# A decoder layer on eight cores: plain f32 weight blocks of 128 columns multiplied as four column tiles of 32

## The chip, the cores and the metric

The kernel is one program on the 8 cores of one Trainium2 chip. Each core computes 64 of the 512 positions of the output, with inputs of its own cut to its window; the cores do not talk to each other. The metric is the device time of the slowest core in microseconds, as a median of several executions.

## What is computed

One layer of a decoder with post-norm, for 512 positions of 1024 channels, all f32:

```
proj = x @ w_in                      # 7 parts of 1024 columns
u = causal_dwconv(lru_in, 4 taps) + b
h = rg_lru(u, w_rgate, w_igate, ...) # gates by 8 diagonal blocks of 128, linear scan
y_lru = (gelu(lru_gate) * h) @ w_lru_out
y_sc  = (sc_b * causal_dwconv(sc_c * sc_h, 3 taps)) @ w_sc_out
x = layer_norm(ALPHA*x + (sig(g_lru)*y_lru + sig(g_sc)*y_sc) @ w_mix_out)
q = x @ w_q ;  k, v = mem @ w_k, mem @ w_v        # 4 heads, 256 memory tokens
x = layer_norm(ALPHA*x + softmax(q k / 16) v @ w_xo)
gate = causal_dwconv(x @ w_ffn_gate, 3 taps) + b
x = layer_norm(ALPHA*x + (gelu(gate) * (x @ w_ffn_up)) @ w_ffn_down)
```

The recurrence (rg_lru) runs over all positions, so each core computes its input, its gates and its scan for its whole window of up to 512 positions; everything else needs the core's 64 positions and a few before them.

## The kernel before

The weights come as a stream of tiles of 128 x 1024 f32, two to a transfer of 1 MB, which SyncE issues into a ring of ten slots (later twelve). A slot is loaded again when TensorE has counted up `tile_done` for both of its tiles. A tile holds eight blocks of 128 x 128.

TensorE multiplies in two ways. Where many columns move (the input and the gates of the recurrence, 512 positions; the scores; the up and down projections of the FFN, where the weights are the moving side), weights and activations are split by ScalarE and VectorE into a high and a low part in f32r, and three products are summed: helper `three` (lines 537 to 539) and lines 724, 747 and 759. Where the core's own window moves, 100 columns (`WIN`; 64 of its own, the halo and padding), the operands stay plain f32, with no split, and the weight block is stationary. That is done in three places:

- `tile` (line 532): eight matmuls, one for each block of the tile, into one region of 128 partitions x 100 columns in PSUM. It is called for the six window tiles of each of the eight steps of the mixer, for the projections of `w_sc_out`, `w_lru_out`, `w_mix_out`, `w_q`, `w_v`, `w_xo` (by `project` and `project_to_norm`) and for the gate part of the FFN (`ffn_gate`).
- the folded norm in `project_to_norm` (line 638): two tiles, with `dev_gain` moving, 68 columns.
- the queries turned by `w_k` (line 660): eight tiles, two blocks to a region.

The order of TensorE's work is written out by hand. In the mixer each of eight steps c runs: the recurrence's input (24 f32r matmuls of 512 columns), three window tiles of the short convolution, three of the gates, and the recurrence's gates (six f32r matmuls). Then come the projections to the norm, attention, and six segments of the FFN, in which a gate tile, an up part, a down part and small turns (`ffn_up_turn`, line 735) alternate. Waits are carried by the instruction that needs them or, where there are two, by an instruction of their own (line 683 ahead of the product of the probabilities with the memory is such a one).

What is added to the program for one plain f32 block is one matmul; on the engine it is two pairs of a weight load (LDWEIGHTS, shown as PEld) and a matmul, as the counts in the profile show.

Of the kernel before, what the change touches and what calls it, by code (L numbers as in the profile page):

```python
# [28 lines left out]
P = 128  # L29
# [4 lines left out]
KC = D // P  # L34
# [10 lines left out]
WIN = 100  # L45
# [4 lines left out]
N68 = OWN + 4  # L50
# [107 lines left out]
B_Q, B_QT = (7, 3), (0, 4, 1, 2, 5, 6, 7, 3)  # L158
# [10 lines left out]
FOLD, B_FOLD = 2, (4, 7)  # L169
# [5 lines left out]

PREP_STEPS = 25
WARM = 18


def build(nc, xt, memt, memn, stream, gates, params, rows, masks, out):  # L180
    with ExitStack() as ctx:
# [25 lines left out]
        q, att, x2 = sco, gh, merged  # L207
# [37 lines left out]
        dev_gain = later.enter_context(nc.sbuf_tensor("dev_gain", [P, KC, N66 + 2], F32))  # L245
# [35 lines left out]
        ps = ctx.enter_context(nc.psum_tensor("ps", [P, 8, 512], F32))  # L281
# [162 lines left out]
        def loaded(kind, t):  # L444

            if (kind, t) in HEADS:
                return head_loaded[HEADS.index((kind, t))], 16
            slot, _, count = place(kind, t)
            return stream_loaded[slot], count
# [11 lines left out]
        def at_place(kind, t):  # L461
            slot, c0, _ = place(kind, t)
            return slot_of(slot)[:, c0:c0 + TW]
# [4 lines left out]
        def _(sp):  # L468
# [17 lines left out]
            def load_tile(kind, t):  # L486

                _, c0, _ = place(kind, t)
                sp.dma_start(at_place(kind, t), src[kind][t // CH][:, c0:c0 + TW]).then_inc(loaded(kind, t)[0], 16)  # L489
# [25 lines left out]
        def _(pe):  # L515
            mm = nc.tensor.matmul

            def block_of(n, b):
                return at_place("w", n)[:, b * P:(b + 1) * P]

            def arrived(n):

                if n == 1 or n % CH == 0 or n - 1 in LRU_TILES:
                    pe.wait_ge(*loaded("w", n))

            def tile(n, o, rhs, k_wait=None):

                arrived(n)
                for k in range(KC):
                    if k_wait:  # L530
                        k_wait(k)
                    last = mm(o, block_of(n, k), rhs[:, k, :], start=k == 0, stop=k == KC - 1)  # L532
                last.then_inc(tile_done, 1)

            def three(o, w, t, first, last):

                mm(o, w[0], t[0], start=first, stop=False)  # L537
                mm(o, w[0], t[1], start=False, stop=False)  # L538
                return mm(o, w[1], t[0], start=False, stop=last)  # L539

            def region(banks, c):
                b, i = banks[c // 4], c % 4
                return ps[:, b, i * WIN:(i + 1) * WIN]

            def project(n0, banks, rhs, k_wait=None):

                for c in range(KC):
                    tile(n0 + c, region(banks, c), rhs, k_wait if c == 0 else None)


            pe.wait_ge(ident_ready, 2)
            for _ in range(WARM):
                mm(ps[:, 7, 0:P], ident[:, :], ident[:, :], start=True, stop=True)


            def window_tiles(what, c):

                bank = (B_X if what == "short" else B_Y)[c % 2]
                if (what, c) == ("short", 0):
                    pe.wait_ge(xw_ready, len(X_PIECES))  # L560
                if c >= 2:

                    pe.wait_ge(*((x_read, c - 1) if what == "short" else (y_read, 3 * (c - 1))))
                for j in range(3):
                    tile(N_OF[what, c] + j, ps[:, bank, j * WIN:(j + 1) * WIN], xw)
# [32 lines left out]
            for c in range(KC):  # L598
                tile(N_LO + c, region(B_LO, c) if c < KC - 1 else ps[:, B_LO_LAST, 0:WIN], gh,
                     (lambda k: pe.wait_ge(gh_ready, 1)) if c == 0 else None)  # L600
# [4 lines left out]
            def sum_shift(i):  # L605
                pe.wait_ge(pre_ready, i + 1)
                mm(ps[:, B_SHIFT[i], 0:N66], ones_k[:, :], pre[:, 0, :], start=True, stop=True).then_inc(shift_done, 1)

            def sums(i, g):
                for what, t, ready, added, bank, done in ((0, dev, dev_ready, devsum_ready, B_MEAN[i], mean_done),  # L610
                                                          (1, sq, sq_ready, sqsum_ready, B_VAR[i], var_done)):
                    if g < LNG - 1:
                        pe.wait_ge(added, (LNG - 1) * i + g + 1)
                        mm(ps[:, bank, 0:N66], ones[:, :], part[:, what, g, :], start=g == 0, stop=False)  # L614
                    else:
                        pe.wait_ge(ready, LNG * i + g + 1)
                        mm(ps[:, bank, 0:N66], ones[:, :], t[:, KC - 1, :], start=False, stop=True).then_inc(done, 1)

            def project_to_norm(i, n0, banks, rhs, k_wait):

                for c in range(KC - 1):
                    tile(n0 + c, region(banks, c), rhs, k_wait if c == 0 else None)
                    if c == 4:
                        sum_shift(i)
                sums(i, 0)
                tile(n0 + KC - 1, ps[:, B_LAST[i], 0:WIN], rhs)
                sums(i, 1)
                pe.wait_ge(columns_ready, i + 1)
                pe.wait_ge(dg_ready, 2 * i + 2)
                for c in range(FOLD):  # L630
                    n = n0 + KC + c
                    arrived(n)
                    for k in range(KC):
                        if c == 0 and k == 2:
                            sums(i, 2)
                        if c == 0 and k == KC - 1:
                            pe.wait_ge(dg_last, i + 1)
                        last = mm(ps[:, B_FOLD[i], c * N68:(c + 1) * N68], block_of(n, k), dev_gain[:, k, :], start=k == 0,  # L638
                                  stop=k == KC - 1)
                    last.then_inc(tile_done, 1)  # L640

            def normed(i, k):
# [9 lines left out]
            for hd in range(NH):  # L652

                pe.wait_ge(*((q_ready, hd // 2 + 1) if hd else (unfolded, 1)))
                for half in range(2):
                    n = N_QT + 2 * hd + half
                    arrived(n)
                    for e in range(4):
                        for k in range(2):
                            last = mm(ps[:, B_QT[2 * hd + half], e * WIN:(e + 1) * WIN], block_of(n, 2 * e + k),  # L660
                                      q[:, 2 * hd + k, :], start=k == 0, stop=k == 1)
                    last.then_inc(tile_done, 1)


# [1 line left out]
            for g in range(NG):  # L666
# [3 lines left out]
                for e in range(KC):  # L670
                    last = three(ps[0:GR, B_S[g], 0:NM], (qt_hi[:, e, rows_g], qt_lo[:, e, rows_g]),
                                 (mt_hi[:, e, :], mt_lo[:, e, :]), e == 0, e == KC - 1)
                last.then_inc(scores_done, 1)
            for g in range(NG):
                pe.wait_ge(probs_ready, g + 1)
                for m in range(NM // P):
                    last = nc.tensor.transpose(ps[:, B_T[g], m * GR:(m + 1) * GR], probs[0:GR, g, m * P:(m + 1) * P],
                                               ident[0:GR, 0:GR])
# [5 lines left out]
            for e in range(KC):  # L684
                cols = slice(e * P, (e + 1) * P)
                for m in range(NM // P):
                    last = three(ps[:, B_Z[e], 0:ROWS], (mn_hi[:, m, cols], mn_lo[:, m, cols]), (pt_hi[:, m, :], pt_lo[:, m, :]),
                                 m == 0, m == NM // P - 1)
# [3 lines left out]
            for c in range(KC):  # L692
                hd = c // 2
                tile(N_V + c, region(B_ATT, c), z[:, :, hd * N66:hd * N66 + WIN],
                     (lambda k: pe.wait_ge(z_dve if k % 2 else z_act, k // 2 + 1)) if c == 0 else None)
            project_to_norm(1, N_XO, B_XO, att, lambda k: pe.wait_ge(att_ready, k // 4 + 1))


# [95 lines left out]
        def _(act):  # L794
# [109 lines left out]
            def layer_norm(i):  # L904

                for g, (k0, k1, *_) in enumerate(LN[i][2]):
                    act.wait_ge(dev_ready, LNG * i + g + 1)
                    fn(sq[:, k0:k1, :], dev[:, k0:k1, :], ACT.Square).then_inc(sq_ready, 1)
                act.wait_ge(mean_done, i + 1)
                fn(msq[:, :], ps[:, B_MEAN[i], 0:N66], ACT.Square).then_inc(msq_ready, 1)  # L910
                fn(mean[:, :], ps[:, B_MEAN[i], 0:N66], ACT.Copy).then_inc(mean_ready, 1)
                act.wait_ge(rinv_ready, i + 1)
                fn(rstd[:, :], rinv[:, :], ACT.Sqrt).then_inc(rstd_ready, 1)
                act.wait_ge(scaled_ready, i + 1)
                for k in range(4):
                    fn(LN[i][1][:, k, :], pre[:, k, :], ACT.Identity, scale=col(C_LN + 16 * i, k),
                       bias=col(C_LN + 16 * i + 8, k)).then_inc(norm0_ready, 1)
# [564 lines left out]
```

## Time and profile before

| | |
|---|---|
| median of 3 executions | 389.61 us (389.39 to 390.46) |
| span of the profiled execution, slowest core (2) | 387.4 us |
| spans of the eight cores in it | 381.7 to 387.4 us |
| TensorE busy, its weight loads | 369.6 us (95%), 350.0 us (90%) |
| VectorE, ScalarE, GpSimd busy | 204.4, 178.2, 12.8 us |
| DMA | 103.57 MB, mean 267 GB/s |

The profiled execution is read by its span, from the first to the last instruction on the slowest core; the runs' times are taken without a profile and are longer than the span by what lies around it. Engines: PE is TensorE's matmuls, PEld its weight loads, which overlap them; DVE is VectorE, ACT ScalarE, SP SyncE with a queue of DMAs. Durations of single matmuls overlap each other, so the pace of a stretch is its length by its count, not the mean duration. The chain of waits follows the work back from the last instruction to what released each piece.

### The profile page before, as it was taken

The numbers are of one execution on the slowest core, as the hardware profiler recorded it, in microseconds if no ns is written. First come the engines' busy times: TensorE is split into PE (matmuls) and PEld (weight loads), VectorE is DVE, ScalarE is ACT, GpSimd is POOL, SyncE is SP. The second block draws the span as 40 slices with busy tenths as digits, with TensorE's granted clock in tenths as the row PEclk, the third lists the DMA queues.
The fourth block names the chain that finished last, engine by engine and source line by source line (L and its number), as shares of the span: only waits on it lengthen the run. The fifth ranks groups of instructions, "written<-read, shape, count | busy, mean of one in ns | idle before, by whom it ended". The sixth has DMA issues, their size and how long they took to land.

```text
span 387.4 us, 6619 instructions; the slowest of 8 cores (381.7 to 387.4 us)
## 1 busy us (share of the span) xinstructions
PE 369.6 (95%) x2788; PEld 350.0 (90%) x2788; DVE 204.4 (53%) x353; ACT 178.2 (46%) x294; POOL 12.8 (3%) x43
## 2 busy tenths in 40 slices
PE   7796999999999999999999999799999999999993
PEld 7595999998989899999999999799999998999981
DVE  3434437474655647381126422201567787766885
ACT  3413656546373835440105321203247875676770
POOL 0140000000000000000002000000020000000000
PEclk9896999999999999999999999899999999999997
DMA  7999999997649494989099999939969999999701
GB/s 152 351 248 316 334 339 333 354 305 266 187 151 281 157 305 130 308 234 306 21 306 326 343 344 340 383 103 279 296 228 293 339 342 350 343 340 344 285 2 27
DMA packets 15485, 103.57 MB, mean 267 GB/s; under 512 B 1760, under 2 KB 1888, under 8 KB 3552
## 3 DMA queue, kind: packets, MB, share of 16 engines
q1 hardware_dynamic: 14704, 100.00, 79.1%
q10 hardware_dynamic: 752, 3.15, 3.0%
q8 instruction: 22, 0.36, 0.4%
q14 instruction: 7, 0.06, 0.1%
HBM read 102.88 MB, written 0.26 MB: 266 GB/s over the span
## 4 chain that ended last, share of the span: by engine, by line
PE 89%; DMA 6%; SPq 2%; DVE 1%; issue 0%; ACT 0%; DVEq 0%
PE ps L532 52%; DMA ring<-in_stream 6%; PE ps L537 6%; PE ps L724 6%; PE ps L538 6%; PE ps L539 6%; PE ps L747 5%; PE ps L660 4%; PE ps L638 2%; PE ps L735 1%; SPq L494 1%; PE ps L759 1%; PE ps L767 1%; SPq L489 0%; PE ps L614 0%; SPq L500 0%
## 5 line engine op out<-in xcount | busy, mean ns | idle before, releaser
L532 PE MATMUL ps<-act,ring 128*128 128x100 f32 x832 | 95.0, 275 | 0.0
L532 PEld LDWEIGHTS ps<-act,ring 128*128 128x128 f32 x832 | 94.1, 192 | 0.2
L532 PEld LDWEIGHTS ps<-xw,ring 128*128 128x128 f32 x768 | 88.7, 195 | 4.8 <-DMA ring<-in_stream 4.1
L532 PE MATMUL ps<-xw,ring 128*128 128x100 f32 x768 | 88.8, 278 | 3.9 <-DMA ring<-in_stream 3.9
L1052 DVE TENSOR_TENSOR w_lo<-ring,w_hi 128x1024 fp32r<-128x1024 f32 x42 | 48.7, 1220 | 24.7 <-ACT w_hi L832 24.7
L832 ACT ACTIVATE w_hi<-ring 128x1024 fp32r<-128x1024 f32 x42 | 41.0, 1044 | 1.3 <-issue 1.3
L537 PE MATMUL ps<-x_hi,lw_hi 128*128 128x512 f32 x64 | 25.9, 405 | 3.4 <-DVE x_lo L1052 2.1
L538 PE MATMUL ps<-x_lo,lw_hi 128*128 128x512 f32 x64 | 25.5, 399 | 0.0
L539 PE MATMUL ps<-x_hi,lw_lo 128*128 128x512 f32 x64 | 25.5, 399 | 0.0
L1089 DVE SCALAR_TENSOR_TENSOR u<-ps,par,u 128x511 f32<-128x511 f32 (+2 forms) x24 | 18.0, 749 | 14.2 <-ACT u L883 13.7
L1108 DVE TENSOR_SCALAR t_r<-t_r 128x512 f32<-128x512 f32 x8 | 3.4, 427 | 33.3 <-ACT t_r L854 33.3
L724 PE MATMUL ps<-w_hi,x_parts 128*128 128x512 f32 x48 | 19.3, 401 | 0.0
L724 PE MATMUL ps<-w_lo,x_parts 128*128 128x512 f32 x48 | 18.8, 391 | 0.0
L845 ACT ACTIVATE sq<-ps 128x66 f32<-128x66 f32 x8 | 1.8, 226 | 36.7 <-PE ps L532 36.7
L747 PE MATMUL ps<-w_hi,h_parts 128*128 128x256 f32 (+1 forms) x60 | 18.3, 328 | 0.0
L537 PEld LDWEIGHTS ps<-x_hi,lw_hi 128*128 128x128 f32 x64 | 12.3, 193 | 6.6 <-DVE x_lo L1052 2.5
L747 PE MATMUL ps<-w_lo,h_parts 128*128 128x256 f32 (+1 forms) x60 | 17.3, 318 | 0.0
L532 PE MATMUL ps<-act,more 128*128 128x100 f32 x128 | 15.1, 275 | 0.0
L539 PEld LDWEIGHTS ps<-x_hi,lw_lo 128*128 128x128 f32 x64 | 12.4, 194 | 2.7
L538 PEld LDWEIGHTS ps<-x_lo,lw_hi 128*128 128x128 f32 x64 | 12.4, 194 | 2.7
L532 PEld LDWEIGHTS ps<-act,more 128*128 128x128 f32 x128 | 14.7, 192 | 0.0
L532 PE MATMUL ps<-z,ring 128*128 128x100 f32 x128 | 14.4, 275 | 0.0
(210 smaller groups left out, 542.0 us busy)
## 6 DMA issues: line engine op xcount, KB each, us to landing
ring<-in_stream SPq DMA_DIRECT2D x82, 1024.0 KB, 15.0
more<-in_stream SPq DMA_DIRECT2D x9, 1024.0 KB, 15.7
ring<-in_xt SPq DMA_DIRECT2D x3, 512.0 KB, 9.7
ring<-in_stream SPq DMA_DIRECT2D x2, 512.0 KB, 8.0
ring<-in_gates SPq DMA_DIRECT2D x2, 512.0 KB, 22.4
mem_t<-in_memt ACTq DMA_DIRECT2D x1, 1024.0 KB, 11.4
mem_n<-in_memn ACTq DMA_DIRECT2D x1, 1024.0 KB, 17.5
mask<-in_masks ACTq DMA_DIRECT2D x1, 512.5 KB, 11.1
```

What stands on the lines that cost most here:

```text
L494: sp.dma_start(x_piece(i), xt[k0 // 4][:, c0:c0 + (k1 - k0) * S]).then_inc(x_loaded[i], 16)
L532: last = mm(o, block_of(n, k), rhs[:, k, :], start=k == 0, stop=k == KC - 1)
L537: mm(o, w[0], t[0], start=first, stop=False)
L538: mm(o, w[0], t[1], start=False, stop=False)
L539: return mm(o, w[1], t[0], start=False, stop=last)
L638: last = mm(ps[:, B_FOLD[i], c * N68:(c + 1) * N68], block_of(n, k), dev_gain[:, k, :], start=k == 0, stop=k == KC - 1)
L660: last = mm(ps[:, B_QT[2 * hd + half], e * WIN:(e + 1) * WIN], block_of(n, 2 * e + k), q[:, 2 * hd + k, :], start=k == 0, stop=k == 1)
L724: last = mm(ps[:, B_U[s % 2], :], x2_parts[:, 2 * j + i, :], w[:, i * HALF:(i + 1) * HALF], start=j == i == 0 and w is parts[0], stop=j == ...
L747: last = mm(ps[:, B_DN[i], 0:c1 - c0], h_parts[:, s % 2, j, :], w[:, c0:c1], start=s == j == 0 and w is parts[0], stop=False)
L832: fn(w_hi[:, w % WSL, :], arrived("w", n), ACT.Copy).then_inc(whi_ready, 1)
L1052: v.tensor_tensor(dst, raw, hi.bitcast(F32), ALU.subtract).then_inc(ready, 1)
L1089: tap = v.scalar_tensor_tensor(u[:, c % 2, k:S], ps[:, B_IN, 0:S - k], col(C_CW + 8 * k, c), u[:, c % 2, k:S], ALU.mult, ALU.add)
```

## The change

A new helper `columns` takes the place of the one matmul in `tile`, in the folded norm and in the turned queries. It issues four matmuls for a block: each has 32 of the block's 128 columns as its stationary side, all the moving columns, and writes 32 of the 128 output partitions. The built program gives these matmuls the array tile of 128 rows x 32 columns at column 0, 32, 64 and 96; all others keep the whole array. The moving operand, the accumulation over k, the places in PSUM, the waits and the counts of `tile_done` stay; the last of the four carries the count. The f32r products, the sums of the norms and the turns are as before.

```
--- before.py
+++ after.py
@@ -175,6 +175,9 @@
 
 PREP_STEPS = 25
 WARM = 18
+
+
+COLS = 32
 
 
 def build(nc, xt, memt, memn, stream, gates, params, rows, masks, out):
@@ -523,13 +526,19 @@
                 if n == 1 or n % CH == 0 or n - 1 in LRU_TILES:
                     pe.wait_ge(*loaded("w", n))
 
+            def columns(o, w, rhs, first, last):
+
+                for c in range(0, P, COLS):
+                    ins = mm(o[c:c + COLS], w[:, c:c + COLS], rhs, start=first, stop=last)
+                return ins
+
             def tile(n, o, rhs, k_wait=None):
 
                 arrived(n)
                 for k in range(KC):
                     if k_wait:
                         k_wait(k)
-                    last = mm(o, block_of(n, k), rhs[:, k, :], start=k == 0, stop=k == KC - 1)
+                    last = columns(o, block_of(n, k), rhs[:, k, :], k == 0, k == KC - 1)
                 last.then_inc(tile_done, 1)
 
             def three(o, w, t, first, last):
@@ -635,8 +644,8 @@
                             sums(i, 2)
                         if c == 0 and k == KC - 1:
                             pe.wait_ge(dg_last, i + 1)
-                        last = mm(ps[:, B_FOLD[i], c * N68:(c + 1) * N68], block_of(n, k), dev_gain[:, k, :], start=k == 0,
-                                  stop=k == KC - 1)
+                        last = columns(ps[:, B_FOLD[i], c * N68:(c + 1) * N68], block_of(n, k), dev_gain[:, k, :], k == 0,
+                                       k == KC - 1)
                     last.then_inc(tile_done, 1)
 
             def normed(i, k):
@@ -657,8 +666,8 @@
                     arrived(n)
                     for e in range(4):
                         for k in range(2):
-                            last = mm(ps[:, B_QT[2 * hd + half], e * WIN:(e + 1) * WIN], block_of(n, 2 * e + k),
-                                      q[:, 2 * hd + k, :], start=k == 0, stop=k == 1)
+                            last = columns(ps[:, B_QT[2 * hd + half], e * WIN:(e + 1) * WIN], block_of(n, 2 * e + k),
+                                           q[:, 2 * hd + k, :], k == 0, k == 1)
                     last.then_inc(tile_done, 1)
```

On TensorE the mixer's six window tiles of a step stand between the f32r matmuls of the recurrence (`x_hi`, `lw_hi` its input, `u_hi`, `gw_hi` its gates). Before:

```order
L538 MATMUL ps<-x_lo,lw_hi 128x512
L539 MATMUL ps<-x_hi,lw_lo 128x512
L532 MATMUL ps<-xw,ring 128x100 x48
L537 MATMUL ps<-u_hi,gw_hi 128x512
L538 MATMUL ps<-u_lo,gw_hi 128x512
```

And now:

```order
L547 MATMUL ps<-x_lo,lw_hi 128x512
L548 MATMUL ps<-x_hi,lw_lo 128x512
L532 MATMUL ps<-xw,ring 32x100 x192
L546 MATMUL ps<-u_hi,gw_hi 128x512
L547 MATMUL ps<-u_lo,gw_hi 128x512
```

Nothing moved; 48 matmuls with 128 output partitions became 192 with 32 (the helper's matmul stands in line 532 now, and the lines behind it are nine higher).

On TensorE from the two last projections ahead of the first norm to the turned queries (`ones_k`, `ones`: the norm's sums; `dev_gain`: the folded norm), before:

```order
L607 MATMUL ps<-pre,ones_k 128x66
L532 MATMUL ps<-act,ring 128x100 x16
L614 MATMUL ps<-part,ones 128x66 x2
L532 MATMUL ps<-act,ring 128x100 x8
L614 MATMUL ps<-part,ones 128x66 x2
L638 MATMUL ps<-dev_gain,ring 128x68 x2
L617 MATMUL ps<-dev,ones 128x66
L617 MATMUL ps<-sq,ones 128x66
L638 MATMUL ps<-dev_gain,ring 128x68 x14
L532 MATMUL ps<-act,ring 128x100 x32
```

And now:

```order
L616 MATMUL ps<-pre,ones_k 128x66
L532 MATMUL ps<-act,ring 32x100 x64
L623 MATMUL ps<-part,ones 128x66 x2
L532 MATMUL ps<-act,ring 32x100 x32
L623 MATMUL ps<-part,ones 128x66 x2
L532 MATMUL ps<-dev_gain,ring 32x68 x8
L626 MATMUL ps<-dev,ones 128x66
L626 MATMUL ps<-sq,ones 128x66
L532 MATMUL ps<-dev_gain,ring 32x68 x56
L532 MATMUL ps<-act,ring 32x100 x128
```

The order is the same; tiled matmuls and matmuls over the whole array alternate in short stretches here.

## Rows read from the trace of the kernel before

**Rows 1.** Cores: span and mean granted clock.

```profile
core 2: 387.4 us, clock 0.977
```

**Rows 2.** The page: busy us (share of the span) xinstructions; chain by engine and by line.

```profile
PE 369.6 (95%) x2788; PEld 350.0 (90%) x2788; DVE 204.4 (53%) x353; ACT 178.2 (46%) x294; POOL 12.8 (3%) x43
...
PE 89%; DMA 6%; SPq 2%; DVE 1%; issue 0%; ACT 0%; DVEq 0%
PE ps L532 52%; DMA ring<-in_stream 6%; PE ps L537 6%; PE ps L724 6%; PE ps L538 6%; PE ps L539 6%; PE ps L747 5%; PE ps L660 4%; PE ps L638 2%; PE ps L735 1%; SPq L494 1%; PE ps L759 1%; PE ps L767 1%; SPq L489 0%; PE ps L614 0%; SPq L500 
```

**Rows 3.** Chain of waits, pieces in order of time: start us, us, what.

```profile
9.77 22.82 DMA ring<-in_stream
32.63 3.74 PE ps L532 x16
...
36.84 0.43 PE ps L538
...
39.00 0.23 PE ps L538
...
44.23 10.69 PE ps L532 x96
...
161.61 37.49 PE ps L532 x336
...
296.36 0.86 PE ps L735 x8
```

**Rows 4.** Groups by line and shape, PE: xcount | busy us, mean ns | idle before us.

```profile
L532 PE MATMUL ps<-act,ring 128*128 128x100 f32 x832 | 95.0, 275 | 0.0
L532 PE MATMUL ps<-xw,ring 128*128 128x100 f32 x768 | 88.8, 278 | 3.9 <-DMA ring<-in_stream 3.9
...
L660 PE MATMUL ps<-act,more 128*128 128x100 f32 x32 | 3.7, 275 | 0.0
...
L774 PE MATMUL ps<-up,twice 128*64 128x512 f32 x2 | 1.1, 618 | 0.0
L774 PE MATMUL ps<-up,twice 128*64 128x256 f32 x4 | 1.0, 379 | 0.0
```

**Rows 5.** Groups by line and shape, weight loads (PEld).

```profile
L532 PEld LDWEIGHTS ps<-act,ring 128*128 128x128 f32 x832 | 94.1, 192 | 0.2
...
L537 PEld LDWEIGHTS ps<-mt_hi,qt_hi 128*88 128x88 f32 x24 | 3.7, 155 | 0.0
...
L767 PEld LDWEIGHTS ps<-ident,act 128*64 128x64 f32 x16 | 1.7, 136 | 0.7 <-issue 0.7
```

**Rows 6.** Timeline at line 683's wait: weight loads and matmuls of core 2, then core 0.

```profile
245.99 0.19 PEld L537 LDWEIGHTS ps<-pt_hi,mn_hi 128*128 128x128 f32 x1 [1.01 <-issue]
...
246.02 0.36 PE L537 MATMUL ps<-pt_hi,mn_hi 128*128 128x264 f32 x1 [0.87 <-DVE pt_lo L1052]
...
243.86 0.19 PEld L537 LDWEIGHTS ps<-pt_hi,mn_hi 128*128 128x128 f32 x1 [1.02 <-issue]
243.89 0.36 PE L537 MATMUL ps<-pt_hi,mn_hi 128*128 128x264 f32 x1 [0.88 <-DVE pt_lo L1052]
```

**Rows 7.** Timeline, core 2: a start after a wait that the load carries.

```profile
10.00 0.19 PEld L537 LDWEIGHTS ps<-x_hi,lw_hi 128*128 128x128 f32 x1 [1.47 <-DVE lw_lo L1052]
10.01 0.50 PE L537 MATMUL ps<-x_hi,lw_hi 128*128 128x512 f32 x1 [1.28 <-DVE lw_lo L1052]
```

**Rows 8.** The page, DMA queues: packets, MB, share of 16 engines.

```profile
q8 instruction: 22, 0.36, 0.4%
```

**Rows 9.** Windows: us, PE busy (xinstructions), PEclk, DMA share, GB/s.

```profile
162.00:199.00 37.00, 37.00 (x334) 1.00 0.70 221
221.00:234.00 13.00, 13.00 (x118) 1.00 1.00 343
32.70:36.00 3.30, 3.30 (x16) 0.50 1.02 261
```

**Rows 10.** SP's waits: us in total, times, longest us.

```profile
SPq L484 <- PE ps L532: 209.8, 54, 22.2
```

More of the change, by code:

```diff
@@ L177 @@
 WARM = 18
+COLS = 32
 def build(nc, xt, memt, memn, stream, gates, params, rows, masks, out):
@@ L524, in arrived, with columns @@
                     pe.wait_ge(*loaded("w", n))
+            def columns(o, w, rhs, first, last):
+                for c in range(0, P, COLS):
+                    ins = mm(o[c:c + COLS], w[:, c:c + COLS], rhs, start=first, stop=last)
+                return ins
             def tile(n, o, rhs, k_wait=None):
@@ L531, in tile @@
                         k_wait(k)
-                    last = mm(o, block_of(n, k), rhs[:, k, :], start=k == 0, stop=k == KC - 1)
+                    last = columns(o, block_of(n, k), rhs[:, k, :], k == 0, k == KC - 1)
                 last.then_inc(tile_done, 1)
@@ L637, in project_to_norm @@
                             pe.wait_ge(dg_last, i + 1)
-                        last = mm(ps[:, B_FOLD[i], c * N68:(c + 1) * N68], block_of(n, k), dev_gain[:, k, :], start=k == 0,
-                                  stop=k == KC - 1)
+                        last = columns(ps[:, B_FOLD[i], c * N68:(c + 1) * N68], block_of(n, k), dev_gain[:, k, :], k == 0,
+                                       k == KC - 1)
                     last.then_inc(tile_done, 1)
@@ L659, in _ @@
                         for k in range(2):
-                            last = mm(ps[:, B_QT[2 * hd + half], e * WIN:(e + 1) * WIN], block_of(n, 2 * e + k),
-                                      q[:, 2 * hd + k, :], start=k == 0, stop=k == 1)
+                            last = columns(ps[:, B_QT[2 * hd + half], e * WIN:(e + 1) * WIN], block_of(n, 2 * e + k),
+                                           q[:, 2 * hd + k, :], k == 0, k == 1)
                     last.then_inc(tile_done, 1)
```

## The prediction

> **What bounds the kernel now.** First the spans of the cores: core 2 is the slowest, 387.4 us at a mean granted clock of 0.977 [rows 1]; all cores run one program, so core 2 can stand for all. The span lies 2.2 us under the median of the runs (389.6); I make every sum against 387.4 and add the 2.2 at the end. Then the busy times: TensorE is busy for 95% of the span, its weight loads for 90%, VectorE and ScalarE for about half [rows 2]. Then the chain of waits: 89% of it is TensorE, 52% line 532 alone, and lines 660 and 638, the two other places that the change touches, have 4% and 2% [rows 2]. A DMA holds the chain once, early (the 22.82 us piece), and TensorE idles 3.9 us for it before line 532 [rows 4]. So every nanosecond on those three lines is paid in full.
>
> What is one unit of that work? By shape, the three lines have eight groups of matmul records, from x832 down to x32, 832 + 768 + 128 + 128 + 96 + 32 + 32 + 32 = 2048 (the two largest and the smallest are shown) [rows 4], and as many loads. The program has 1024 blocks there, so a plain f32 block is two passes, each one LDWEIGHTS of 128 columns and one MATMUL of 100 (or 68) columns. The chain gives the pace: 96 in 10.69 us, 336 in 37.49 us, 111.4 and 111.6 ns a pass [rows 3]. 2048 x 111.5 ns = 228.4 us, 59% of the span. The other 159.0 us are not touched.
>
> Which half of a pass sets the 111.5? Durations grow with columns. A load takes 192 ns at 128 columns, 155 at 88, 136 at 64 [rows 5]: (192 - 136)/64 = 0.875 ns a column, so 128 columns occupy about 112 ns: the whole pass. A matmul of plain f32 takes 618 ns at 512 columns and 379 at 256 [rows 4]: 0.93 ns a column, 93 ns for 100. Eight passes with only 64 columns moving (line 735) still need 0.86 us, 107 ns each [rows 3]. So **the weight load bounds a pass**, and the stream of 93 ns hides behind it.
>
> **What the change does to a pass.** It adds no data, no wait and no DMA. One load and one matmul become four loads of 32 columns and four matmuls, each of the same 100 moving columns, into four groups of 32 partitions. Three prices must be put on it.
>
> (a) The columns loaded stay 4 x 32 = 128: 4 x 28 = 112 ns if loads follow each other. Nothing is saved unless loads of different tiles run side by side. Each load may also pay a fixed part again: the 107.5 ns of line 735 against 111.5 here leaves 4 ns, so 4 x 32 = 128 ns as the dear end. Bounds: 93 ns (loads side by side, the stream bounds) to 128 ns.
>
> (b) The stream: four matmuls of 93 ns each, of different columns of the array. Side by side they cost 93 ns in all, one after the other 4 x (93 + 4) = 388 ns. Nothing in the trace has two tiles in the array at once; these are both ends. I take side by side, because they share neither columns of the array nor partitions of the output.
>
> (c) **The number of instructions.** A pass goes from 2 to 8. What can TensorE's sequencer issue? The steady state says only that it needs no more than 111.5/2 = 56 ns each. A closer look is possible where the sequencer itself, not the queue behind it, was held: line 683 waits by an instruction of its own, and the chain shows "issue" after it. There the first load starts at 245.99 and its matmul at 246.02; on core 0 at 243.86 and 243.89 [rows 6]. Where the instructions had already been queued behind a wait carried by the load, the matmul starts within 0.01 us of its load (10.00 and 10.01) [rows 7]. The difference is what it takes to issue one more matmul: about 30 ns (27 to 34 with the rounding). I take it for a load too, which is the weakest step here: the nearest rows are the two above, and the upper end is 56. Then 8 x 30 = **240 ns a pass**, and this, not (a) or (b), bounds it. The row's other reading is that 30 ns is a start-up after a wait and a steady stream issues faster; with 16 ns each (128 ns a pass) (a) would take over. I take 30 because it is measured with nothing else in the way.
>
> The Trainium skill (TensorE: Matmul & The Clock Gate, "Wait — 56ns, not 53.3ns?") puts the sequencer's microcode at about 62 ns per MATMUL. If that stands for a load and its matmul together, 4 x 62 = 248 ns a pass, 16 us more in the whole; if each costs 62, a pass before would need 124 ns, and the chain excludes it [rows 3].
>
> (d) Going from 128x128 blocks to tiles and back. I count 25 stretches of tiled work (8 in the mixer, 5 in each of the two projections with their norm sums, 7 in the FFN gates), 50 changes. If each lets the array run empty it costs what a matmul lasts beyond its stream, 275 - 93 = 182 ns [rows 4]: 9 us. If the queue covers it, 0. I take 5.
>
> (e) Instruction fetch: queue q8 brings 22 packets of 16 KB (0.36 MB) for 5,576 TensorE records [rows 8]; now there are 17,864, 3.2 times as many, so 1.15 MB. At 30 ns each a packet of 256 lasts 7.7 us, and the packets took 0.4% of 16 x 387 us, 25 us for 22, so 1.1 us each. Cost 0 while issue is at 30 ns; if issue were fast this would be the next thing to bind.
>
> (f) What gets cover: the transfers. At 111.5 ns a pass the DMA share is 1.00 in the stage of the queries and 0.70 in the projections after the mixer [rows 9], and SP mostly waits for line 532 to free slots, 209.8 us in all [rows 10]. With a slower TensorE all of it is hidden, the 3.9 us idle too: -3.9. VectorE and ScalarE, half idle, follow at the same cost.
>
> Sum: 2048 x 240 = 491.5; rest 159.0 - 3.9 = 155.1; changes 5; span 651.6; with the 2.2, **654 us**. With 27 to 34 ns and 0 to 9 us for (d): 600 to 723.
>
> **The clock.** The granted clock is 1.00 in those stretches, and at 0.50 (1.2 GHz) 16 passes took 3.74 us, 234 ns each [rows 3, 9]. An issue-bound pass of 240 leaves the array half empty. If the clock fell for that, tiled passes would change little (234 is under 240), but the f32r work after each stretch, 0.23 us a matmul, would start at 0.43 [rows 3]. I put no cost in and leave the upper part of the range for it.
>
> **Rivals.**
> - *Issue is quick, the array bounds.* (a) with its dear end, 128 ns a pass: + 2048 x 16.5 ns = +34, **424 us**, and anything up to the forecast if issue takes between 16 and 27 ns. For it: the one row behind (c) may be a start-up. Against: it was the same on both cores shown.
> - *Faster.* Each tile loads its own 28 ns while another streams, so the 93 ns stream bounds the pass: up to 2048 x 18.5 = 38 us less. It decides if an instruction issues in under 93/8 = 12 ns and loads overlap. I take half of it as lost to stretches where the DMA share is already 1.00 [rows 9]: about **370 us**. For it: the load bounds today, as shown. Against: 12 ns against the 30 seen. The Trainium skill (TensorEngine Tiling (Array Packing), "Key Properties") says that different tiles can load and multiply in parallel; no row here shows it, and by it alone this rival would win.
> - *Tiles one after the other.* 388 ns a pass, +566, **956 us**. For it: in the trace no two matmuls ever overlap in their streams. Against: the tiles share nothing in the array. The Trainium skill (TensorE: Matmul & The Clock Gate, "The mechanism") lets a load pass matmuls in flight only for another row group, and these tiles all have the same rows; but here loads of the same rows do run under matmuls, since 90% and 95% busy add up to far more than one.
> - *Nothing changes.* The four small loads add up to the same 112 ns and nothing else shows: **390 us**.
>
> **Chances.** Issue-bound 0.52; array-bound or between 0.26; faster 0.06; one after the other 0.13; no change 0.03. A measurement can tell 0.3%, 1.2 us. Faster 0.06, same 0.03, slower 0.52 + 0.26 + 0.13 = 0.91. The range takes no change, array-bound and issue-bound, 0.81 together: 385 to 725 us; the likeliest case alone is 600 to 723.
>
> **What would show it.** Line 532 should have 4 x 1856 = 7424 matmul records of 32x100 plus those of lines 660 and 638, 8192 in all. In the chain a 48-block stretch of the mixer (96 passes, now 384 records) should take about 23 us instead of 10.69; loads should start about 60 ns apart, with gaps, PEld busy well under 90%; the wait before line 532 for the DMA is gone and the DMA share falls to about 0.6. Four matmuls starting within a few ns of each other, and 384 records in 12 us, would mean that the array bounds and (c) is wrong; matmul starts 93 ns or more apart would mean one after the other; a PEclk of 5 in the mixer, that the clock went too.

## The result and the profile after

The changed kernel takes **490.83 us** (median of 4 runs, 484.64 to 492.49), the kernel before 390.03 us beside it: ratio 1.2543, 95% interval 1.2495 to 1.2591. It is slower by about 101 us. The forecast was 654 us, slower by 264. In some executions the cores of one die ran at a lower granted clock and took longer; the times of the experiments below leave those out.

The page of the changed kernel, with the lines that answer to [rows 2, 4, 8] (the helper has drawn all three places into line 532; lines behind it are nine higher):

```profile
span 489.1 us, 18907 instructions; the slowest of 8 cores (464.7 to 489.1 us)
...
PE 371.7 (76%) x8932; PEld 329.2 (67%) x8932; DVE 204.3 (42%) x353; ACT 179.3 (37%) x294; POOL 12.6 (3%) x43
...
PEclk9788889799897988999877789897799797888898
...
q8 instruction: 70, 1.15, 1.0%
...
PE 70%; issue 22%; DVE 3%; ACT 2%; DMA 2%; SPq 0%; DVEq 0%; ACTq 0%
...
L532 PE MATMUL ps<-act,ring 128*32 128x100 f32 x3712 | 102.5, 272 | 47.0 <-issue 45.3
...
L532 PE MATMUL ps<-xw,ring 128*32 128x100 f32 x3072 | 78.7, 265 | 33.9 <-issue 33.9
```

Its cores now lie 24 us apart. The slowest (span, mean granted clock):

```profile
core 6: 489.1 us, clock 0.882
```

TensorE no longer fills its span: 76% in place of 95%. The granted clock has lost a tenth: 0.882 in the mean on core 6, where it was 0.977 on the slowest core before [rows 1]. The queue of instructions, q8, brings 70 packets in place of 22. And a new releaser stands behind line 532, "issue": the engine waited for nothing that the profile shows. The same in the waits of core 6 (us in total, times, longest):

```profile
PEld ps L532 <- issue: 105.9, 51, 5.9
PE ps L532 <- issue: 91.8, 38, 5.7
```

How these waits lie is the most telling view. Pieces of the chain of waits of core 6, start us, us, what, from the mixer and the projections behind it:

```profile
26.76 2.95 PE ps L532 x128
29.71 5.16 issue
...
95.11 4.32 PE ps L532 x193
99.43 2.92 issue
102.35 2.95 PE ps L532 x128
105.30 1.87 issue
107.17 1.58 PE ps L532 x63
...
203.38 2.95 PE ps L532 x128
206.34 1.33 issue
207.66 2.95 PE ps L532 x128
210.61 1.60 issue
212.21 2.95 PE ps L532 x127
...
232.94 2.95 PE ps L532 x128
235.90 5.71 issue
241.61 5.56 PE ps L532 x128
```

A full piece is 128 matmuls in 2.95 us, then mostly 1.3 to 5.7 us of "issue", then 128 matmuls again. 128 matmuls are 32 passes: **92 ns a pass, where the kernel before needed 111.5** [rows 3]. So the array got faster, not slower. But 128 matmuls and 128 loads are 256 instructions, and q8 shows what 256 is: the kernel has 17,864 - 5,576 = 12,288 more TensorE instructions than the one before and q8 brings 70 - 22 = 48 more packets, 256 instructions a packet; 1.15 MB in 70 packets is 16.4 KB a packet, so 64 bytes an instruction. TensorE stops where a packet ends, though not at every end: the 193 matmuls from 95.11 us, right behind f32r work, which uses instructions up more slowly, run over one end without a stop. From one start to the next it is 4.28 us (203.38 to 207.66), 4.55 us (207.66 to 212.21) and, at the longest shown, 8.67 us (232.94 to 241.61).

The packets themselves can be seen in that long stop. From 232.94 to 239.00 us q8 brings none; from 239.00 to 241.61 it brings one, and at 241.61 TensorE goes on:

```profile
q8 instruction: 1, 0.02, 3.6%
```

Within a piece the tiles run side by side. The timeline of PEld and PE at the start of the piece of 95 us:

```profile
95.03 0.16 PEld L532 LDWEIGHTS ps<-xw,ring 128*32 128x32 f32 x8 [0.35 <-issue]
95.04 0.29 PE L532 MATMUL ps<-xw,ring 128*32 128x100 f32 x4
```

Eight loads lie in 0.16 us and four matmuls in 0.29, hardly more than the 0.27 of one. One after the other, at the 28 ns a load that the prediction counts, eight loads would need 0.22 us. Windows of three of the stops, with the piece ahead of the second (us, PE busy, PEclk, DMA share, GB/s):

```profile
206.34:207.66 1.32, 0.00 (x0) 1.00 0.61 186
...
229.54:232.49 2.95, 2.95 (x128) 1.00 0.02 6
232.49:232.94 0.45, 0.00 (x1) 1.00 0.86 146
...
29.71:34.87 5.16, 0.00 (x0) 0.77 1.00 307
```

A stop is 1.3 us long where the DMA engines carry 186 GB/s, 0.45 us after a piece in which they rested (share 0.02), and 5.16 us where they are full. In the last the granted clock fell too, in the mean to 0.77, and to 0.50 in its last 1.87 us (33.00 to 34.87).

Where the 101.7 us between the spans (489.1 and 387.4) come from, on core 6: stops +106 (21.7% of 489.1 in the chain is "issue"); quicker passes -39 (64 pieces of 2.95 us are 189, against 228.4); line 532 has 42.3% of the chain, 207 us, so 18 more than those 189, time in which its pieces ran at the 1.2 GHz level (128 in 5.56 us instead of 2.95) or were cut by changes of tiling; and all the rest +17, most of it the mixer's f32r matmuls, 16.6% of 489.1 = 81 us against 17.2% of 387.4 = 67, which now often start at the low level. The sum is +102.

### The profile page after: what moved, and what is told of

Its sections match the earlier page's. It is cut to its first block, busy times and chain, and to the rows that moved or that the text cites. A ratio compares the mean times of both kernels' runs of the same rounds, so it can differ in the third digit from the quotient of the medians.

```text
span 489.1 us, 18907 instructions; the slowest of 8 cores (464.7 to 489.1 us)
## 1 busy us (share of the span) xinstructions
PE 371.7 (76%) x8932; PEld 329.2 (67%) x8932; DVE 204.3 (42%) x353; ACT 179.3 (37%) x294; POOL 12.6 (3%) x43
## 3 DMA queue, kind: packets, MB, share of 16 engines
q1 hardware_dynamic: 14704, 100.00, 63.1%
q8 instruction: 70, 1.15, 1.0%
## 4 chain that ended last, share of the span: by engine, by line
PE 70%; issue 22%; DVE 3%; ACT 2%; DMA 2%; SPq 0%; DVEq 0%; ACTq 0%
PE ps L532 42%; PE ps L546 6%; PE ps L547 5%; PE ps L548 5%; PE ps L733 5%; PE ps L756 3%; DMA ring<-in_xt 2%; ACT w_hi L841 1%; PE ps L744 1%; DVE w_lo L1061 1%; PE ps L768 1%; PE ps L623 1%; PE ps L776 0%; DVE stats L1327 0%; DVE pre L1220 0%
## 5 line engine op out<-in xcount | busy, mean ns | idle before, releaser
L532 PE MATMUL ps<-act,ring 128*32 128x100 f32 x3712 | 102.5, 272 | 47.0 <-issue 45.3
L532 PEld LDWEIGHTS ps<-act,ring 128*32 128x32 f32 x3712 | 93.0, 121 | 54.8 <-issue 53.0
L532 PE MATMUL ps<-xw,ring 128*32 128x100 f32 x3072 | 78.7, 265 | 33.9 <-issue 33.9
L532 PEld LDWEIGHTS ps<-xw,ring 128*32 128x32 f32 x3072 | 74.1, 118 | 39.0 <-issue 39.0
L546 PE MATMUL ps<-x_hi,lw_hi 128*128 128x512 f32 x64 | 27.8, 435 | 3.8 <-DVE lw_lo L1061 3.1
L532 PE MATMUL ps<-act,more 128*32 128x100 f32 x640 | 20.0, 288 | 10.0 <-issue 9.9
L532 PEld LDWEIGHTS ps<-act,more 128*32 128x32 f32 x640 | 18.0, 129 | 11.1 <-issue 11.0
L733 PE MATMUL ps<-w_lo,x_parts 128*128 128x512 f32 x48 | 21.5, 448 | 2.5 <-issue 2.5
L733 PE MATMUL ps<-w_hi,x_parts 128*128 128x512 f32 x48 | 22.5, 468 | 0.0
L917 ACT ACTIVATE sq<-dev 128x264 f32<-128x264 f32 (+2 forms) x6 | 2.1, 350 | 42.2 <-DVE dev L1196 26.9
```

What stands on the lines that cost most here:

```text
L532: ins = mm(o[c:c + COLS], w[:, c:c + COLS], rhs, start=first, stop=last)
L733: last = mm(ps[:, B_U[s % 2], :], x2_parts[:, 2 * j + i, :], w[:, i * HALF:(i + 1) * HALF], start=j == i == 0 and w is parts[0], stop=j == ...
```

## The experiments

The theory after this profile: **instructions bound the kernel.** They come to TensorE in packets of 256, a packet takes 3.5 to 8 us from start to start, by and large the more the busier the DMA engines are with weights, and a stretch that uses up 256 faster than that stops. Rivals: my own step (c), a steady pace of 30 ns an instruction in the sequencer; tiles of 32 or the changes of tiling themselves; the array.

### Half as many instructions: tiles of 64 columns

```
-COLS = 32
+COLS = 64
```

> The change with tiles of 64 columns in place of 32: a pass has 4 instructions, not 8. Theory (fetch of instructions bounds): one tiled pass of the changed kernel takes 86 ns while instructions are at hand, and it stops every 128 matmuls (256 instructions, one 16 KB packet) for 1.3 to 5 us. With 64 columns 256 instructions are 64 passes, 5.5 us of work for the array, longer than the 4.55 us from packet to packet in a quiet stretch: stalls mostly gone, pass 86 to 90 ns, time 340 to 370 us, faster than before. Rival (the sequencer needs 30 ns an instruction, the prediction's step c): 120 ns a pass, about 407 us. Rival (a pass of 86 comes from tiles of 32 alone; two loads of 64 do not run side by side): about 107 ns a pass, 380 us.

Measured: **361.83 us** (360.92 to 363.20), ratio to the kernel before 0.9298 (0.9276 to 0.9320). It is faster than both kernels, and than the one before by 27 us. Its page:

```profile
PEclk9898999999999999999999998998999999999978
DMA  7999999999979579996999999599999999999401
...
q8 instruction: 38, 0.62, 0.7%
...
PE ps L532 41%; DMA ring<-in_stream 11%; PE ps L546 6%; PE ps L547 6%; PE ps L548 6%; PE ps L756 5%; PE ps L733 4%; PE ps L744 2%; SPq L497 1%; PE ps L768 1%; SPq L492 1%; ACT w_hi L841 1%; DVE hst L1136 1%; PE ps L623 1%; PE ps L776 1%
```

and three pieces of its chain of waits:

```profile
41.12 8.39 PE ps L532 x192
...
196.45 1.92 issue
...
313.30 22.27 DMA ring<-in_stream
```

192 matmuls, two to a pass, take 8.39 us: 87 ns a pass, no slower than with tiles of 32, so two loads of 64 run side by side as four of 32 do, and the rival with 107 is out. The sequencer's 30 ns is out as well (it gives 407 us). "Issue" holds 3% of the chain, and the stops that are left have up to 1.9 us. In their place the weight stream comes to the fore: the DMA row is at 9 nearly throughout, and a DMA holds the chain for 22 us in the FFN.

### Is it the stream that makes the stops long?

```
-sp.dma_start(slot_of(slot), src[kind][i]).then_inc(stream_loaded[slot], 16)
+n = LIGHT if before is not None and slot < SLOTS and kind == "w" else CH * TW   # LIGHT = 64
+sp.dma_start(slot_of(slot)[:, 0:n], src[kind][i][:, 0:n]).then_inc(stream_loaded[slot], 16)
```

Both light kernels leave most weights out and multiply by what lies in the slots, so only their times count. The stream's queue keeps its 14,704 packets and carries 22.8 MB in place of 100.0.

> The changed kernel, but each transfer into the first ten slots of the ring after their first filling carries 64 of 2048 columns, with the same waits and counts; what the weights hold is then stale, and most of the stream's bytes are left out. Theory (instruction packets wait behind the weight stream): stops per 256 instructions shrink from 1.3 to 5 us to about 0.5 us, the value seen where the stream rested; 365 to 380 us. Rival (a packet takes a fixed 4.55 us whatever the traffic): 64 x 4.55 + 155 = 446 us or more. Rival (sequencer's pace): unchanged, near 490 us.

> Control for the run before: the same light stream in the kernel before. All theories: TensorE bounds it and its packets come every 14 us, so it loses only the early wait for a weight transfer: 383 to 389 us.

Measured: the changed kernel with the light stream 391.2 us (390.4 to 391.7; ratio 1.0059, 1.0037 to 1.0082), so all but 2 or 3 of the 101 us went with the bytes. The kernel before with the light stream, 389.3 us, ratio 1.0017 (0.9995 to 1.0039): no change. So the stream costs the kernel before nothing and the changed one nearly its whole loss. The chain of waits of the changed kernel, with the light stream:

```profile
160.09 2.95 PE ps L534 x128
163.05 0.50 issue
163.55 2.95 PE ps L534 x128
166.50 0.50 issue
167.00 2.95 PE ps L534 x127
```

A stop here has 0.50 us: from start to start 3.45 us (163.55 to 167.00), 13.5 ns an instruction. That is about the best among the full pieces shown; the changed kernel itself has 3.40 us (229.54 to 232.94) after its quiet piece. I had expected 365 to 380 us, and that missed: "issue" still holds 10.5% of its chain, 41 us, among them stops of 4.6 us where other transfers run, and that takes back the 39 us that the quicker passes save. Of the 99 us between the two spans (489.1 and 389.8) the stops are 65; the rest lies in line 532's pieces and in the f32r work, which with the light stream ran less at the lower clock (0.965 in the mean on its slowest core, against 0.882). What makes a packet wait behind the stream (the engines, the memory, a queue) stays open; that it does is shown.

### The price of a change of tiling

The kernel before gets the helper `columns`, with tiles of 32, and in line 532's tiles uses it for the last of the eight blocks alone:

```
 for k in range(KC):
-    last = mm(o, block_of(n, k), rhs[:, k, :], start=k == 0, stop=k == KC - 1)
+    if k == KC - 1:
+        last = columns(o, block_of(n, k), rhs[:, k, :], False, True)
+    else:
+        last = mm(o, block_of(n, k), rhs[:, k, :], start=k == 0, stop=False)
```

> The kernel before, but in line 532's tiles the last of eight blocks is multiplied as four column tiles, the other seven whole: 116 tiles, 232 changes of the array's tiling, only 1,392 more instructions pairs' halves. Theory (a change of tiling costs 93 ns: the first tiled matmul after an f32r matmul comes 318 ns on, not 226): +232 x 93 ns = 21.6 us, less 116 x 2 x 25 ns = 5.8 us for the quicker passes: about 405 us. Rival (changes are free and the stalls are all): 384 to 392 us. Rival (a change drains 182 ns each): +36 us, 426 us.

Measured: 416.3 us (414.1 to 418.8), ratio 1.0710 (1.0652 to 1.0768), +27.5. With the 5.8 us that the quicker passes save it is 33.3 us for 232 changes: **about 144 ns each**, not 93 and not the rival's 182. The chain says nearly the same of one tile (core 5):

```profile
47.03 1.74 PE ps L544 x14
48.76 0.31 PE ps L532 x8
49.07 1.74 PE ps L544 x14
```

1.74 + 0.31 = 2.05 us for a tile that had 16 x 111.5 = 1.78, or 1.73 with its two quick passes: 0.32 for the pair of changes, 160 ns each. I had read off the way into tiles alone. In the changed kernel this is at most 50 x 160 ns = 8 us, so it isn't what cost 101.

### As many instructions without tiles of 32

```
-for k in range(KC):
-    if k_wait:
-        k_wait(k)
-    last = columns(o, block_of(n, k), rhs[:, k, :], k == 0, k == KC - 1)
+for h in HALVES:            # slice(0, 50), slice(50, 100); COLS = 64
+    for k in range(KC):
+        if k_wait and h is HALVES[0]:
+            k_wait(k)
+        last = columns(o[:, h], block_of(n, k), rhs[:, k, h], k == 0, k == KC - 1)
```

> Tiles of 64 columns, but lines 532's tiles and the turned queries go through their blocks twice, once for moving columns 0 to 49 and once for 50 to 99. As many instructions as the change, 8 a pass, with no tile of 32. Array: each tile loads 64 columns (53 to 58 ns) twice a pass, about 116 ns a pass, so 397 us if nothing but the array counts. Theory (fetch of instructions bounds): 256 instructions are 3.7 us of array work and come every 3.5 to 8 us, as in the change: 465 to 500 us, stops of 0.5 to 5 us every 128 matmuls. Rival (the stops belong to tiles of 32 columns): 395 to 405 us with no stops.

Measured: 479.74 us, ratio 1.2309 (1.2214 to 1.2404). With tiles of 64 and nearly the changed kernel's count of instructions (8,804 matmuls against 8,932) the stops are back. The chain of waits:

```profile
202.78 3.94 PE ps L533 x128
206.72 1.16 issue
207.88 3.94 PE ps L533 x127
```

Again 128 matmuls, again a stop; the pieces are longer (3.94 us, the array has more to do), the stop shorter, the whole 5.10 us. Not all of the loss is stops. Of the 89 us between the spans (476.0 and 387.4) "issue" has 53 (11.2% of the chain). Line 533 has 26 more than the 228 us of the kernel before, as a pass needs 3.94/32 = 123 ns here, not the 116 I expected; the rest is 9. With 123 ns the array alone would give about 413 us (389 + 2048 x 11.5 ns), above my rival's 395 to 405, but the stops that this rival ruled out are there. The clock isn't the cause of this loss: it was 0.945 in the mean on the slowest core.

### Less work for the array

```
-WIN = 100
+WIN = 68
```

in the changed kernel, in the kernel before, and with tiles of 64 (the 32 columns left out are padding).

> The change (tiles of 32 columns) with a window of 68. Array work of a pass falls from 86 to about 60 ns, the instructions stay. Theory (fetch of instructions bounds): the stops grow by what the array saves, 475 to 495 us. Rival (array, tiling or clock bound): 2048 x 26 ns less, about 437 us.

> The kernel before with a window of 68. If the load of 128 columns bounds a pass, as the prediction's second step has it, nothing changes: 387 to 391 us. If the stream did, 32 x 0.83 ns x 2048 = 54 us less.

> Tiles of 64 columns, and the window of moving columns cut from 100 to 68 (the 32 cut are padding that no result uses). Array: stream 57 ns, load 58, about 60 ns a pass in place of 86. Theory: 256 instructions are then 3.8 us of work, at the edge of what fetching brings in a quiet stretch, and the weight stream is the next bound (84% of the DMA engines' time at 361 us): 345 to 362 us. Rival (array alone counts): 2048 x 26 ns less than 362, 309 us.

Measured: the changed kernel 478.44 us, ratio 1.2309 (1.2218 to 1.2401). A third less to stream bought some 9 to 12 us (by the ratios and by the times) of the 53 that the array should save. In the chain of its slowest core line 532 has 38 us less than in the changed kernel, and "issue" 29 us more (28.1% of 480.9 = 135). The kernel before: 389.3 us, ratio 1.0008 (0.9981 to 1.0036), no change, so the load of 128 columns did bound its pass. With tiles of 64: 358.2 and 360.2 us, too close to 361.8 and with too few runs for an interval; I call it unclear against 361.8. The rival of 309 us is out all the same, and "issue" holds 9% of that chain. Two pieces and their stops of the changed kernel with the window of 68:

```profile
198.48 2.10 PE ps L532 x128
200.58 3.55 issue
...
213.76 2.10 PE ps L532 x128
215.86 3.00 issue
218.86 5.83 PE ps L532 x256
...
229.66 2.10 PE ps L532 x128
231.76 6.56 issue
```

128 matmuls now pass in **2.10 us: 8.2 ns for each of 256 instructions**, and stops grew to 3 us and more. This is the direct answer to step (c): whatever the sequencer needs, it is no more than 8.2 ns an instruction while it has them.

The time from start to start doesn't follow the work between. It is 5.10 us here (213.76 to 218.86) with pieces of 2.10 us, and was 5.10 with pieces of 3.94; a long one is 8.66 us (229.66 + 2.10 + 6.56 = 238.32), where the changed kernel had 8.67 with a piece of 2.95. That is what a supply with a pace of its own looks like. Nor does it follow the traffic exactly: the changed kernel had 4.55 us at 234 GB/s (207.66 to 212.21), and the 5.10 us with pieces of 3.94 came at 209 GB/s.

### What bounds the version with 64 columns

```
 # first run: COLS = 64, with the light stream as above
 # second run: COLS = 64, the FFN's gate tiles whole, in `tile`:
-    last = columns(o, block_of(n, k), rhs[:, k, :], k == 0, k == KC - 1)
+    if n >= N_FFN:
+        last = mm(o, block_of(n, k), rhs[:, k, :], start=k == 0, stop=k == KC - 1)
+    else:
+        last = columns(o, block_of(n, k), rhs[:, k, :], k == 0, k == KC - 1)
```

> Tiles of 64 columns with the light stream of e2_light_after (most of the stream's bytes left out, weights stale). Theory: with 64 columns the time is set by the weight stream and by the array, no longer by instructions. Without the stream the array is left: 387 - 2048 x 25.5 ns + 5 for changes of tiling = 340, and stops near zero: 335 to 350 us against 362. Rival (something else of the 64-column kernel bounds it, the stream is hidden): 357 to 362.

> Tiles of 64 columns everywhere but in the FFN's gates, whose 22 tiles are multiplied whole again. Theory (with 64 columns the weight stream bounds the FFN, a DMA holds the chain there): the 22 x 16 x 25.5 ns = 9 us that the array saves there are hidden, so 360 to 364 us, no change against e1_cols64. Rival (TensorE bounds the FFN too): 369 to 371 us.

Measured, with the light stream: 350.2 us (348.99 to 350.98), at the upper edge of the 335 to 350 that I expected; ratio 0.9003 (0.8976 to 0.9029), against 0.9298 with the whole stream: the stream costs it about 3%. The chain of that light kernel in its last stretch of the FFN (310 to 345 us), by line:

```profile
by line: DVE w_lo L1063 24.9%; ACT w_hi L843 19.9%; PE ps L770 10.7%; issue 8.5%; PE ps L758 8.2%; DVE stats L1329 4.1%; DVE act L1337 3.6%; ACT cg L994 3.2%; PE ps L746 3.2%; PE ps L785 2.9%; DVE cg L1296 2.5%; DVE act L1344 2.1%; ACT up L
```

Here VectorE's and ScalarE's splitting of the FFN weights leads, so in this stretch a quicker array gains little even without the stream. With the FFN's gates whole: 364.2 us, ratio 0.9393 (0.9371 to 0.9414). Of the 9 us that the array saves there about 1% of the time, 3.7 us, shows. That lies between my two expectations: part of the saving is hidden in the FFN and part isn't. By what it is hidden, the stream or the splitting, these runs don't separate.

## Why the prediction came out as it did

- **What bounds the kernel: right.** All on TensorE, on the three lines; the load of 128 columns and not the stream sets a pass [rows 3, 5]. A window of 68 changed nothing.
- **(a) and (b), the array: the mechanism right at its good end.** A tiled pass takes 87 to 92 ns, where the stream of 93 was the low end; with 68 moving columns it fell to 2.10/32 = 66 ns, so the stream bounds it. Four loads run side by side, and four streams too. The Trainium skill (TensorEngine Tiling (Array Packing), "Key Properties") says that tiles load and multiply in parallel; the trace agrees, eight loads in 0.16 us. The rule of the Trainium skill on row groups that spoke for the rival "one after the other" (TensorE: Matmul & The Clock Gate, "The mechanism") did not hold these loads back, though all have the same 128 rows.
- **(c), 30 ns an instruction: wrong, and this is the step that failed.** The first matmul after line 683's wait stands 0.03 us behind its load [rows 6]; I took a start for a pace. In a steady stretch it is at most 8.2 ns. The alternative reading was written beside it, with 16 ns as an example, and was given half the chance. The Trainium skill (TensorE: Matmul & The Clock Gate, "Wait — 56ns, not 53.3ns?") states its 62 ns of microcode per MATMUL for hardware decode that is off. Here 128 matmuls with their loads in 2.10 us are 16.4 ns a pair, so no such cost was paid; which way this chip decoded no run shows.
- **(e), fetch of instructions: named and priced at nothing; with (c) gone, this term is what was missing.** "If issue were fast this would be the next thing to bind" was right. Its price was not: I took the 1.1 us in which a packet moves for the time from packet to packet. A packet still moves in 1.1 us (1.0% of 16 x 489.1 us, for 70), but from one to the next it is 3.4 us in quiet and 4.3 to 8.7 us beside other transfers. With 64 packets in the tiled stretches the stops come to 106 us, and the sum had 0. The trace of before bounds that interval only from above: 336 passes in 37.49 us without a stop [rows 3] use a packet up in 128 x 111.6 ns = 14.3 us, and this upper end should have stood in the range of (e).
- **(d), changes of tiling:** 5 us taken, at most 8 by the measured 144 to 160 ns.
- **(f), the transfers:** the early wait for weights did go. But I had them down as hidden at no cost, and they are what makes the stops long. Hardly anything waits for their data any more (a DMA has 2% of the chain), and yet they hold up the packets of instructions.
- **The clock:** no cost was put in; it took up to some 30 us (most of the +18 and of the +17 above), as the prediction feared for the f32r work. In the stop of 29.71 us the level fell within the stop itself (0.50 in its last 1.87 us); whether the lighter pieces alone would lower it was not separated.
- **The rivals.** "Faster" had the array right and lost to the packets: its condition (an instruction in under 12 ns) was met. It came true once the number of instructions was halved. The measured 491 us lies among the times that the rival "array-bound" allows for an instruction every 16 to 27 ns, and inside the whole range; that is luck, since no instruction needed so long and the array wasn't what bound it.

The forecast of 654 and the measured 491 lie on the same side, but the size was off by a factor of 2.6 in the change, since a uniform 240 ns a pass was summed where the truth is about 92 ns and a stop behind most packets, that is, after each 32 passes.

## What to carry to other kernels

Before cutting matmuls into array tiles, count instructions: a stretch that uses up 256 of them (one packet of q8) in less than about 3.4 us in quiet, or 4.3 to 8.7 us beside a weight stream, as measured here, will stop for the rest of that time once the packets fetched ahead are used up, whatever the array could do. Split as coarsely as gives the gain: where 100 columns move past plain f32 weights, two tiles of 64 took the pass from 111.5 to 87 ns and the kernel from 389 to 362 us, four tiles of 32 took the pass no further and cost 101 us. And read a pace from a long even stretch or from a limit that moves with the work, never from the first instruction after a wait.

## What the runs showed of the hardware that was not expected

- TensorE stops at the end of a packet of 256 instructions if it has used up what came faster than the next one comes: start to start 3.40 to 3.45 us with almost no traffic, 4.28 and 4.55 us at 230 and 234 GB/s (203.38 to 212.21), 8.67 us with the DMA engines at a share of 0.91 (232.94 to 241.61); in the kernel before, at 14 us or more a packet, nothing of it is seen.
- Loads and matmuls of different column tiles of the same rows start 7 ns apart (eight loads in 0.16 us, one of which lasts 0.11), and tiles of 64 and of 32 columns have nearly the same pass (87 and 92 ns).
- A change of the array's tiling costs 144 to 160 ns next to plain f32 blocks.
